# Six experts at 64 slots instead of three, and the large experts' down projection in plain fp32

### Which function is being tuned?

```
def moe_swiglu(x, w_router, w_gate, w_up, w_down):
    logits = xt @ w_router                       # 256 x 8
    top_val, top_idx = lax.top_k(logits, 2)
    top_w = jax.nn.softmax(top_val)
    ...
    for e in range(8):
        y = y + gates[:, e:e + 1] * swiglu(xt, w_gate[e], w_up[e], w_down[e])
```

### What was edited?

Two of the eight places are large now (0 and 4) and six small. The large steps are spread among the small ones: two at the start, one after every three or four small steps, two at the end. A large expert's two down units a step aren't split any more: `plain_down` multiplies the 96 hidden columns, in fp32 in `h_plain`, with the unit as it lies in the ring. Such a unit has no cast and no residue, it takes no part buffer, and the ring's place is free only when PE has used it. Place 1's tokens are now picked between steps 0 and 1 and turned in step 1; before, that was done in steps 2 and 3. Small places load 64 token rows instead of 96. The copies of a finished small place are made in the step behind its last one, not two behind.

```
-BIG_V, SMALL_V = (0, 2, 3, 5, 7), (1, 4, 6)
+BIG_V, SMALL_V = (0, 4), (1, 2, 3, 5, 6, 7)
...
+    big = [(v, j) for v in BIG_V for j in range(MOE_STEPS)]
+    few = [(v, j) for v in SMALL_V for j in range(MOE_STEPS)]
+    order = [big.pop(0), big.pop(0)]
+    for n_small, n_big in ((4, 1), (3, 1)) * 5 + ((7, 2),):
+        order += [few.pop(0) for _ in range(n_small)] + [big.pop(0) for _ in range(n_big)]
...
-SLOT_AT = {2: 1, 4: 2, 6: 3, 8: 4, 10: 5, 12: 6, 14: 7}
+SLOT_AT = {1: 1, 5: 2, 14: 3, 21: 4, 24: 5, 32: 6, 41: 7}
...
-SENT_AT = {FINAL[v] + (1 if v in BIG_V else 2): v for v in range(E - 1)}
+SENT_AT = {FINAL[v] + 1: v for v in range(E) if v != LAST_V}
...
-                    sp.wait_ge(lo_done, u.count(-RING))
+                    sp.wait_ge(used if plain_before else lo_done, u.count(-RING))
...
+            def load_moe(i, src):
+                load_block(moe_unit(i), src, i >= RING and PLAIN[i - RING])
...
+            def hi_moe(i):
+                if not PLAIN[i]:
+                    hi(moe_unit(i))
...
+            def plain_down(n, units, which=(0, 1), slot=0):
+                v, j = ORDER[n]
+                pe.wait_ge(h_hi_done, n + (FFN_STEPS + 1))
+                for i in which:
+                    u = moe_unit(units[i])
+                    pe.wait_ge(raw_full[u.raw], u.filled())
+                    for k in range(2):
+                        for c in range(2):
+                            last = pe.matmul(banks[0:SLOTS, c, :], h_plain[:, slot, 2 * i + k, 0:SLOTS],
+                                             raw[:, u.raw, k * D + c * HALF:k * D + (c + 1) * HALF], ...)
+                    last.then_inc(used, 1)
...
+            pe.wait_ge(idx_ready, 1)
+            slots(1)
             step_gate_up(1, bank=2, between=0)
+            turn_at(1)
             step_down(0)
             step_turn(1)
...
-                if n in SENT_AT and SENT_AT[n] in SMALL_V:
-                    y_shifts(SENT_AT[n])
...
                 step_turn(n)
+                if n in SENT_AT and SENT_AT[n] in SMALL_V:
+                    y_shifts(SENT_AT[n])
```

More of the change, by code:

```diff
@@ L57 @@
 SMALL = 64
-BIG_V, SMALL_V = (0, 2, 3, 5, 7), (1, 4, 6)
-SMALL_AFTER = ((3, 4, 5, 6, 8, 9, 10), (15, 16, 17, 18, 20, 21, 22), (24, 25, 26, 27, 29, 30, 31))
-RANK_OF = np.array([7, 2, 3, 4, 1, 5, 0, 6], np.float32)
+BIG_V, SMALL_V = (0, 4), (1, 2, 3, 5, 6, 7)
+LAST_V = BIG_V[-1]
+RANK_OF = np.array([7, 5, 4, 3, 6, 2, 1, 0], np.float32)
 def step_order():
[L65 to L70, removed]
+    big = [(v, j) for v in BIG_V for j in range(MOE_STEPS)]
[3 more added lines that the diff above has]
+        order += [few.pop(0) for _ in range(n_small)] + [big.pop(0) for _ in range(n_big)]
     return order
@@ L183, with __init__ @@
 class Unit:
-    def __init__(self, s, k=0, part=None, behind=PARTS):
-        self.s, self.k, self.own, self.behind = s, k, part, behind
+    def __init__(self, s, k=0, part=None, behind=PARTS, step=1):
+        self.s, self.k, self.own, self.behind, self.step = s, k, part, behind, step
     def count(self, ahead=0):
@@ L622, in hi @@
                     act.wait_ge(used, u.count(-u.behind))
-                act.copy(tile_hi(u, n), raw[:, u.raw, 0:n]).then_inc(hi_done, 1)
+                act.copy(tile_hi(u, n), raw[:, u.raw, 0:n]).then_inc(hi_done, u.step)
+            def hi_moe(i):
+                if not PLAIN[i]:
+                    hi(moe_unit(i))
             def warm(func):
@@ L1045, in y_low_copy @@
             def y_low_copy(n):
-                act.wait_ge(used, moe_unit(6 * n - 3).count())
+                act.wait_ge(used, moe_unit(6 * n + 3).count())
                 for i in range(2):
@@ L1169, in lo, with lo_moe @@
                 dve.tensor_tensor(tile_lo(u, n), raw[:, u.raw, 0:n], tile_hi(u, n).bitcast(F32),
-                                  ALU.subtract).then_inc(lo_done, 1)
+                                  ALU.subtract).then_inc(lo_done, u.step)
+            def lo_moe(i):
+                if not PLAIN[i]:
+                    lo(moe_unit(i))
             def norm_apply(n, gain):
@@ L2406, in last @@
                 units = [(e, 38 + i, 0) for i in range(2)]
-                gate_up(base, [(e, 34 + i, 0) for i in range(4)], tokens=t_big[0 if sweep else (len(BIG_V) - 1) % 2])
+                gate_up(base, [(e, 34 + i, 0) for i in range(4)], tokens=t_big[0])
                 pe.wait_ge(idx_ready, v + 1)
@@ L2414, in last, with last_first @@
                 scatter(sweep, s)
+            def last_first():
+                n = STEPS - 1
+                before, units = [6 * n + 2, 6 * n + 3], [6 * n + 4, 6 * n + 5]
+                gate_up(U_MOE, [(0, 6 * n - 2 + i, 0) for i in range(4)], tokens=t_big[(len(BIG_V) - 1) % 2])
+                pe.wait_ge(idx_ready, E)
+                turn_pick(0)
+                plain_down(n - 1, before, (0,))
+                turn_hid(n)
+                plain_down(n - 1, before, (1,))
+                plain_down(n, units, slot=1)
+                scatter(0, n)
             def turn_at(n):
@@ L2496, in step_down @@
                         pe.wait_ge(y_free, 2 * (SENT.index(before) + 1))
-                    moe_down(U_MOE, [(0, first_unit + i, 0) for i in range(2)], n, start=j == 0,
-                             stop=j == MOE_STEPS - 1, which=which)
+                    plain_down(n, [first_unit, first_unit + 1], which)
             def step_turn(n):
@@ L2537, in _ @@
                 step_turn(n)
-            last(E - 1, U_MOE, 0)
+                if n in SENT_AT and SENT_AT[n] in SMALL_V:
+                    y_shifts(SENT_AT[n])
+            last_first()
             pe.wait_ge(over_set, 1)
@@ L2704, in experts_first @@
                 pool.wait_ge(sorted_set, 1)
+                pick_rows(1, 1, places, (gate_v, place_v))
                 for n in range(1, STEPS):
```

146 lines of the change are left out of this document (83 added, 63 removed).

### Where does the old version spend its time?

One profiled execution on the slowest core, in us unless ns is written; L12 is line 12 of the kernel. 1 busy time (PEld: TensorE's weight loads), 2 busy tenths in 40 slices (PEclk: granted clock), 3 DMA queues, 4 the chain that ended last, 5 costly groups with the idle time before them and its releaser, 6 DMA issues.

```text
span 1365.5 us, 18288 instructions
## 1 busy us (share of the span) xinstructions
PE 1331.8 (98%) x7233; PEld 1123.6 (82%) x7233; DVE 1107.3 (81%) x885; ACT 975.5 (71%) x930; POOL 168.7 (12%) x103
## 2 busy tenths in 40 slices
PE   8989999999999999999999999999999999999996
PEld 7888999999999778777877888777877877787784
DVE  4664655555666599999999989999999999999995
ACT  5465544446556667888788878888888888878883
POOL 4251000000000132574400000000000000000001
PEclk8999999999999999999999999999999999999998
DMA  9305755554542389999999999999999999999992
GB/s 372 121 1 185 207 186 184 184 184 154 204 144 86 111 332 401 404 419 407 412 421 419 421 401 390 422 421 421 408 411 421 414 411 421 421 411 422 418 418 98
DMA packets 67203, 433.24 MB, mean 317 GB/s; under 512 B 8160, under 2 KB 10336, under 8 KB 18992
## 3 DMA queue, kind: packets, MB, share of 16 engines
q1 hardware_dynamic: 60320, 418.01, 76.4%
q0 software_dynamic: 3360, 12.22, 3.0%
q10 hardware_dynamic: 3440, 1.91, 0.8%
HBM read 426.09 MB, written 6.03 MB: 316 GB/s over the span
## 4 chain that ended last, share of the span: by engine, by line
PE 74%; DVE 11%; DMA 9%; ACT 4%; issue 1%; SPq 0%; DVEq 0%; ACTq 0%
PE banks L1887 21%; PE banks L1889 20%; PE banks L1888 20%; DMA raw<-in_moe_w_gate 9%; DVE w_lo L1169 6%; ACT w_hi L623 2%; PE banks L2451 2%; DVE qk_lo L1169 2%; PE banks L2120 2%; PE banks L2452 2%; ACT qk_hi L623 1%; PE banks L2108 1%; PE banks L2488 1%; PE banks L2490 1%; PE banks L2462 1%
## 5 line engine op out<-in xcount | busy, mean ns | idle before, releaser
L1169 DVE TENSOR_TENSOR w_lo<-raw,w_hi 128x2048 fp32r<-128x2048 f32 (+1 forms) x312 | 711.2, 2297 | 134.4 <-ACT w_hi L623 132.9
L623 ACT CAST w_hi<-raw 128x2048 fp32r<-128x2048 f32 (+1 forms) x312 | 592.5, 1909 | 161.8 <-PE banks L1889 125.5
L1169 DVE TENSOR_TENSOR qk_lo<-raw,qk_hi 128x2048 fp32r<-128x2048 f32 x84 | 192.0, 2286 | 13.0 <-ACT qk_hi L623 12.1
L623 ACT CAST qk_hi<-raw 128x2048 fp32r<-128x2048 f32 x84 | 160.0, 1905 | 14.3 <-PE banks L1889 9.5
L1887 PE MATMUL banks<-w_hi,t_hi 128*128 128x512 f32 (+2 forms) x444 | 164.7, 371 | 2.9 <-DVE w_lo L1169 1.5
L1889 PE MATMUL banks<-w_lo,t_hi 128*128 128x512 f32 (+2 forms) x444 | 161.6, 364 | 0.0
L1888 PE MATMUL banks<-w_hi,t_lo 128*128 128x512 f32 (+2 forms) x444 | 161.5, 364 | 0.0
L1887 PE MATMUL banks<-t_hi,w_hi 128*128 128x256 f32 x544 | 155.5, 286 | 0.9 <-DVE t_lo L1190 0.9
L1888 PE MATMUL banks<-t_hi,w_lo 128*128 128x256 f32 x544 | 154.3, 284 | 0.0
L1889 PE MATMUL banks<-t_lo,w_hi 128*128 128x256 f32 x544 | 154.2, 284 | 0.0
L1887 PE MATMUL banks<-w_hi,h_hi 128*128 128x512 f32 x300 | 118.8, 396 | 0.2 <-DVE w_lo L1169 0.2
(11 more groups left out here) (358 smaller groups left out, 2261.9 us busy)
## 6 DMA issues: line engine op xcount, KB each, us to landing
raw<-in_moe_w_gate SPq DMA_DIRECT2D x112, 1024.0 KB, 9.9
raw<-in_moe_w_up SPq DMA_DIRECT2D x112, 1024.0 KB, 9.3
raw<-in_moe_w_down SPq DMA_DIRECT2D x112, 1024.0 KB, 9.7
raw<-in_na_w_qkv SPq DMA_DIRECT2D x12, 1024.0 KB, 4.8
raw<-in_ffn_w_gate SPq DMA_DIRECT2D x11, 1024.0 KB, 5.0
raw<-in_ffn_w_up SPq DMA_DIRECT2D x11, 1024.0 KB, 5.1
raw<-in_ffn_w_down SPq DMA_DIRECT2D x11, 1024.0 KB, 4.9
raw<-in_w_in_e SPq DMA_DIRECT2D x6, 1024.0 KB, 15.7
```

The lines of the kernel that those rows point to most:

```text
L623: act.copy(tile_hi(u, n), raw[:, u.raw, 0:n]).then_inc(hi_done, 1)
L1169: dve.tensor_tensor(tile_lo(u, n), raw[:, u.raw, 0:n], tile_hi(u, n).bitcast(F32), ALU.subtract).then_inc(lo_done, 1)
```

### How fast was the old version?

| | |
|---|---|
| three runs | 1365.59, 1367.9, 1369.03 us; median 1367.9 us |
| profiled execution | span 1365.5 us, first to last instruction |
| PE, DVE, ACT, POOL busy | 98%, 81%, 71%, 12% of the span |
| moved by DMA | 433.24 MB, mean 317 GB/s |
| the experts' stage | from about 475 us to the end |

### What was expected?

The prediction took loads to bound the kernel from step 5 on, engines just below. Its terms, 7.6 - 5.4 + 2.5 + 0.5 + 1 = +6.2 us, on the median 1367.9 gave 1374 us, range 1362 to 1384.

### What happened to the run time?

New time over old: 1.009, so slower.

The changed kernel takes 1378.49 us (median of 4 runs, 1377.08 to 1379.49), the kernel before 1366.74 (4 runs); the ratio is 1.009 with a 95% interval of 1.0070 to 1.0109. That is 11.7 us slower, where +6.2 was forecast: the time lies inside the range of 1362 to 1384 us, and 4.5 us above the 1374 that was predicted.

The account below looks back on a forecast made before the run.

Parts of the forecast that it names:

- The limit: From step 5 on, loads set the pace at 14.92 us a step, 421 GB/s; lighter engines gain 0.
- Just enough room: From step 5 on, PE, DVE and ACT were said to fit just below the time of the loads.
- The start: First steps: PE waits for POOL's second pick and the tokens' landing, so the queue restarts late; +7.6 us, 5 to 10.2.
- Fewer rows: Steps 5 to 55: 832 rows loaded and added instead of 1088, at 2.03 us per 96; -5.4 us.
- Plain units hold the ring: Small steps behind large ones: plain units free their places late, only where an expert ends; +2.5 us, 0 to 6.
- five late steps: Steps behind large steps 10, 19, 28, 37, 46, where a small expert ends: PE starts late, lacking 0.5 us each.
- 763 to 771 us: Sign of a right forecast: the time from step 5's gate to step 55's in the changed kernel.
- Step 21: POOL's pick of place 4 begins later, within the step ahead of its need; +0.5 us, 0 to 5.
- The end: Last steps: four plain units cost 3.4 us more, PE arrives 2 to 3 us sooner; +1 us, 0 to 4.
- Faster loads: Rival: DVE's residues set the pace, so fewer free the ring sooner; 1344 us, milder form 1364; chance 0.10.
- The ring starving in every plain step: Rival: PE reaches plain units 3 us later than worked out, all pairs lack time; +22, 1393 us; chance 0.12.
- The clock: Rival: PE's clock falls at its waits, at the start and in five late steps; +6.6 more, 1380 us; chance 0.10.

Follow-up runs that it names:

- e7: Kernel before, own order and 96-row loads kept, with only the five large experts' down units multiplied plain in fp32 from the ring: 1410.69 us, ratio 1.0319.
- e9: Kernel before, loading only half of each down unit, so part of the product uses older weights: 1364.36 us, ratio 0.9993.
- e10: Changed kernel, loading only half of each down unit, so part of the product uses older weights: 1334.49 us, ratio 0.9767 against the kernel before.
- e3: Changed kernel with a finished small expert's shifts moved behind the next step's first gate unit, ACT's output copies behind the hidden rows' split: 1380.2 us, ratio 1.0093.
- e4: Changed kernel with only the last two steps' four down units split and multiplied in three passes: 1374.09 us, ratio 1.0059.
- e5: e3 with the turn of a small expert's tokens, and its split, moved ahead of the late step's gate/up: 1375.73 us, ratio 1.0056.
- e1: Changed kernel with its order and 64 slots, but the large experts' down units split and multiplied in three passes as before: 1364.55 us, ratio 0.9975.
- e11: e1 with 96 token rows instead of 64 loaded and added for the small experts too: 1369.23 us, ratio 1.0014.
- e12: Changed kernel with all down units split and three large steps first and three last, instead of two and two: 1370.77 us, ratio 1.0031.

### Why was the prediction right or wrong?

**The limit.** Right for the changed kernel: 14.88 us a step and 422 GB/s where POOL is still, and 47.6 us less of PE without a gain. For the kernel before it was half right. "Just enough room" below the loads was, for PE, none: e7 and e9. The argument from a full DMA was weak, as e9 shows too: its DMA share is 0.94 at 350 GB/s, so a high share doesn't prove that the transfers are the limit. What shows it is the step that stays with less work on PE, and e10, where it falls with fewer bytes.

**The start.** Mechanism and times right up to step 3's gate (20.0 for 20.3, 27.7 for 27.5). The term was +7.6; it measured 5.5, since more came back by step 5's gate than the 2.2 counted: from step 3's gate to there 27.6 us, 32.1 before. Executions with the same start (e3, e4, e5) gave 3.8 to 6.6. One part of its cause was put wrongly: the tokens' landing counts for little by itself, as PE, held by the pick and by a fall of the clock, comes no sooner than they do (0.28 us of waiting, none in e1). And e1, without plain units, still loses 3.6 at the start, so what the plain units cost there stays open.

**Fewer rows.** Mis-sized: -5.4 by 2.03 us per 96 rows. At e11's 0.43 per 32 rows the 256 rows are worth 3.4, and e1, which has them, has a middle 3.6 shorter.

**Plain units hold the ring.** This step failed in size: +2.5, from 0 to 6, against 9.0 between e1 and the changed kernel. The mechanism is shown by the queue's waits for PE and by e1. PE's time alone doesn't explain the middle, where e10 gets through the same matmuls in 736.6 us; a ring with more places, the direct test, was not tried. The forecast's 0 where no expert ends came true. Its five late steps, at 0.5 us each, measured 1.5 each (7.7 in all); e5, with PE in time there, leaves 1.8 of the 7.7. For the 2.7 between steps 5 and 12 it had no term. e3 shows that the wait for ACT was only the last of two: behind it stood the split of the tokens, which the forecast had not named. The middle came out at +5.4 = 9.0 - 3.6, outside the 763 to 771 us that were given as its mark.

**Step 21.** +0.5 was forecast; e1's middle with the same pick leaves no loss to put down to it.

**The end.** +1 was forecast and 4.3 came. The 3.4 for plain matmuls measured 2.7. The 2 to 3 us that PE was to come sooner failed: the last small expert's copies and shifts stand ahead of the last step, and there the clock fell (1.4 us, gone in e4).

**Rivals.** Faster loads: no stretch shows them. The ring starving in every plain step: no, the still steps keep 14.9, and what the queue waits behind a plain step without an expert's end comes back in the next; e7's loss is PE's own time as well. The clock: true in part, and more than its chance of 0.10 said. In the changed kernel's profiled execution it fell three times in the experts' stage while PE had work (near 492, 912 and 1335), not in every late step; the last lies on the path. The Trainium skill, page "TensorE: Matmul & The Clock Gate", section "HAM oscillation", has waits for DMA throttle the array each time. The traces bear it out only in part: e12's fall behind 6.81 us of waiting for the token rows agrees, but the three falls here stand behind waits for POOL, for DVE and ACT, and for ACT, and the same 1.8 us wait brought one in the changed kernel and none in e4.

The medians differ by 11.7 and the three parts by 15.2, so by its parts the sum of 6.2 was further off than the medians show: the rows saved less than forecast, the plain units and the end cost more, and only the start cost less. How much of the 3.9 us ahead of the experts belongs to which runs stays open.

### What carries over to other kernels?

Where a load queue refills a ring, ask who frees a place and how late: work that moves from the engine that frees early (here DVE's residue) to the one that ends the chain (PE) holds the place longer, even if it is less work; here that cost time mostly where this engine was late as well. Two limits at the same height hide each other; lighten each alone, and then both, before calling one the bound. A wait that is moved often uncovers the next one behind it, so read the new profile at the same place before believing the first.

### What was not expected of the hardware?

DMA engines showed a busy share of 0.94 at 350 GB/s (e9), where 421 GB/s showed as full: the share says little on how near the limit is. A transfer of 64 rows by number costs the loads not much less than one of 96: 32 rows make 0.43 us of difference where the 96-row add cost 2.03. The first load of rows by number held POOL for 4.33 us in the changed kernel, 6.54 in e12 and 6.50 in the earlier trace rows, and not only the first: four of the six later ones in the changed kernel held it for 6.5 to 6.7. What makes them long stays open. The clock's falls differ between kernels that do the same at that place: at the end none in e4 and one in the changed kernel, behind the same wait.
